# Feed-forward products of the plain pairs issued two at a time on TensorE

**Profile.** One profiled execution on the slowest core, in us unless ns is written; L12 is line 12 of the kernel. 1 busy time (PEld: TensorE's weight loads), 2 busy tenths in 40 slices (PEclk: granted clock), 3 DMA queues, 4 the chain that ended last, 5 costly groups with the idle time before them and its releaser, 6 DMA issues. The chain is left out here.

```text
span 1753.9 us, 27631 instructions
## 1 busy us (share of the span) xinstructions
PE 1732.4 (99%) x9074; PEld 1475.8 (84%) x9074; DVE 1264.0 (72%) x2517; ACT 1011.6 (58%) x1963; POOL 1037.5 (59%) x686
## 2 busy tenths in 40 slices
PE   9999999999999999999999999999999999999997
PEld 8878888888888888888898788888887898888887
DVE  7279889877799888813363888897878998887034
ACT  4555887843476776722244558877445676766223
POOL 5446679654436777754434466895543367777542
PEclk9999999999999999999999999999999999999998
DMA  5323221223232323243323343122332332322332
GB/s 180 99 90 126 84 76 61 71 86 96 97 120 97 121 97 117 77 128 100 97 80 103 97 119 91 59 70 65 99 102 96 101 117 98 120 97 97 120 102 67
DMA packets 51558, 171.82 MB, mean 98 GB/s; under 512 B 6368, under 2 KB 8672, under 8 KB 51424
## 3 DMA queue, kind: packets, MB, share of 16 engines
q1 hardware_dynamic: 50560, 168.84, 29.6%
q10 hardware_dynamic: 864, 1.28, 0.3%
HBM read 162.76 MB, written 2.10 MB: 94 GB/s over the span
## 5 line engine op out<-in xcount | busy, mean ns | idle before, releaser
L699 POOL TENSOR_TENSOR sb_wl<-sb_wraw,sb_wh 128x1024 fp32r<-128x1024 f32 x205 | 498.1, 2434 | 486.9 <-ACT sb_wh L862 475.3
L862 ACT ACTIVATE sb_wh<-sb_wraw 128x1024 fp32r<-128x1024 f32 x199 | 210.3, 1058 | 262.5 <-PE banks L1316 151.6
L1314 PE MATMUL banks<-sb_x_both,sb_wh 128*128 128x512 f32 (+1 forms) x672 | 267.9, 399 | 5.9 <-DVE sb_u L2447 3.6
L1316 PE MATMUL banks<-sb_x_both,sb_wl 128*128 128x512 f32 (+1 forms) x672 | 253.3, 377 | 0.0
L1315 PE MATMUL banks<-sb_x_both,sb_wh 128*128 128x512 f32 (+1 forms) x672 | 252.6, 376 | 0.0
L1757 PE MATMUL banks<-sb_t_both,sb_wh 128*128 128x512 f32 x640 | 174.7, 394 | 0.0
L2039 DVE TENSOR_TENSOR sb_u<-sb_u,banks 128x512 f32<-128x512 f32 x31 | 21.3, 687 | 186.6 <-PE banks L1316 186.6
L1314 PEld LDWEIGHTS banks<-sb_x_both,sb_wh 128*128 128x128 f32 x672 | 127.0, 189 | 27.5 <-issue 7.9
L1316 PEld LDWEIGHTS banks<-sb_x_both,sb_wl 128*128 128x128 f32 x672 | 126.5, 188 | 24.2
L1936 DVE SCALAR_TENSOR_TENSOR banks<-sb_hconv,sb_par,banks 128x512 f32<-128x512 f32 x192 | 142.7, 743 | 0.5
L1314 PE MATMUL banks<-sb_hh,sb_wh 128*128 128x512 f32 (+1 forms) x374 | 142.3, 380 | 0.1
(11 more groups left out here) (397 smaller groups left out, 4620.7 us busy)
## 6 DMA issues: line engine op xcount, KB each, us to landing
sb_wraw<-in_weights SPq DMA_DIRECT2D x256, 512.0 KB, 3.5
sb_wraw2a<-in_weights SPq DMA_DIRECT2D x24, 512.0 KB, 3.5
sb_wraw2b<-in_weights SPq DMA_DIRECT2D x24, 512.0 KB, 4.4
sb_u<-in_x SPq DMA_DIRECT2D x8, 256.0 KB, 7.2
sb_q_raw<-sb_qn_t SPq DMA_DIRECT2D x16, 128.0 KB, 2.2
sb_k_raw<-sb_kn_t SPq DMA_DIRECT2D x16, 128.0 KB, 2.3
out<-sb_u SPq DMA_DIRECT2D x16, 128.0 KB, 1.9
sb_q_raw<-sb_qr_t SPq DMA_DIRECT2D x16, 64.0 KB, 2.0
```

Source lines behind the costliest of these rows:

```text
L699: nc.gpsimd.tensor_tensor(wl[:, t % WS, :], wraw[:, t % 2, :], wh[:, t % WS, :].bitcast(F32), ALU.subtract).then_inc(lo_ready, 1)
L862: nc.scalar.activation(wh[:, t % WS, :], wraw[:, t % 2, :], ACT.Copy).then_inc(hi_ready, 1)
L1314: nc.tensor.matmul(out, wh_, xh_, start=start, stop=False, skip_group_check=onto)
L1316: return nc.tensor.matmul(out, wl_, xh_, start=False, stop=stop, skip_group_check=onto)
```

**Starting point.**

| | us |
|---|---|
| time, median of 3 runs (lowest to highest) | 1756.84 (1755.76 to 1757.09) |
| time of the profiled execution | 1755.99 |
| its span in the profile | 1753.9 |
| TensorE matmuls busy | 1732.4 (99%) |
| TensorE weight loads busy (overlap the matmuls) | 1475.8 (84%) |
| VectorE busy | 1264.0 (72%) |
| GpSimd busy | 1037.5 (59%) |
| ScalarE busy | 1011.6 (58%) |
| wide matmuls of the plain pairs, line 1757 (1120) | 174.7 + 131.0 |

**Reference program.**

```python
f_gate, f_up = jnp.split(x @ w_ffn_in, 2, axis=-1)
ffn = (jax.nn.silu(f_gate) * f_up) @ w_ffn_out
ple = jax.nn.sigmoid(x @ w_ple_gate) * (p_i @ w_ple_proj)
return layer_norm(ALPHA * x + ffn + ple, ln2_g, ln2_b)
```

**Patch.** The unit function is cut into the weights' wait (low_weights), the wait for the bank and earlier products (room), a wide run and a narrow run. For plain pairs, s3 is taken together with s4 of the pair before (j > NG), and a12 with a22: both wide runs, then both narrow runs. The wide run waits for the high weights only, the narrow run for the low ones. The other engines' lists are as before.

```diff
@@ -1706,11 +1706,15 @@
                         pe.wait_ge(r_low, layer + 1)
                     project(T_R + 2 + c, first, xh, xl, DK, [R_BANKS[1][c]], waits=c == 0)
 
-                def unit(i):
+                def place(i):
+
+                    kind, j = FFN_UNITS[i]
+                    return {"a12": B_BANK, "s3": E_BANK, "a22": E_BANK}.get(kind, A_BANK[j % 2])
+
+                def low_weights(i):
 
                     kind, j = FFN_UNITS[i]
                     at = layer * NS + j
-                    source, k0, token = PRODUCT[kind]
                     if kind in ("a12", "a22"):
                         arrived(T_S + TILE_UNIT_AT[(kind, j)], first)
                     elif kind == "a11":
@@ -1719,8 +1723,11 @@
                         pe.wait_ge(s3_low, layer * (NS - POOL_SUM) + (j - POOL_SUM + 1))
                     else:
                         pe.wait_ge(unit_low, layer * NLOW + (LOW_UNIT_AT[(kind, j)] + 1))
-                    if j == 0 and source == "t":
-                        pe.wait_ge(t_low, layer * 4 + (T_LOWS.index(k0) + 1))
+
+                def room(i):
+
+                    kind, j = FFN_UNITS[i]
+                    at = layer * NS + j
                     if kind == "a11" and j == 1:
                         pe.wait_ge(ffn_s, layer * NR + NR)
                     elif kind == "a11" and j >= NG + 2:
@@ -1745,23 +1752,46 @@
                         pe.wait_ge(m7_copied, at + 1)
                     elif kind == "s1":
                         pe.wait_ge(u2_copied, at + 1)
-                    bank = {"a12": B_BANK, "s3": E_BANK, "a22": E_BANK}.get(kind, A_BANK[j % 2])
-                    onto = kind not in ("a11", "a12", "s3")
+
+                def wide(i):
+
+                    kind, j = FFN_UNITS[i]
+                    source, k0, token = PRODUCT[kind]
+                    pe.wait_ge(unit_high, layer * NU + (i + 1))
+                    room(i)
+                    for k in range(KH):
+                        both = (x_both[:, :, k0 + k, token:token + HALF] if source == "x" else
+                                t_both[:, k0, k].rearrange("p w t -> p (w t)"))
+                        out = psum[:, place(i), :]
+                        if source == "x":
+                            out = out.rearrange("p (w t) -> p w t", w=2)
+                        nc.tensor.matmul(out, ring(wh, i)[:, k * P:k * P + P], both,
+                                         start=k == 0 and kind in ("a11", "a12", "s3"), stop=False, skip_group_check=True)
+
+                def narrow(i):
+
+                    kind, j = FFN_UNITS[i]
+                    source, k0, token = PRODUCT[kind]
+                    low_weights(i)
+                    for k in range(KH):
+                        tok_h = xh[:, k0 + k, token:token + HALF] if source == "x" else t_hi[:, k0, k]
+                        last = nc.tensor.matmul(psum[:, place(i), 0:HALF], ring(wl, i)[:, k * P:k * P + P], tok_h,
+                                                start=False, stop=k == KH - 1, skip_group_check=True)
+                    last.then_inc(unit_used, 1)
+
+                def unit(i):
+
+                    kind, j = FFN_UNITS[i]
+                    source, k0, token = PRODUCT[kind]
                     if j >= NG:
-                        for k in range(KH):
-                            both = (x_both[:, :, k0 + k, token:token + HALF] if source == "x" else
-                                    t_both[:, k0, k].rearrange("p w t -> p (w t)"))
-                            out = psum[:, bank, :]
-                            if source == "x":
-                                out = out.rearrange("p (w t) -> p w t", w=2)
-                            nc.tensor.matmul(out, ring(wh, i)[:, k * P:k * P + P], both,
-                                             start=k == 0 and not onto, stop=False, skip_group_check=True)
-                        for k in range(KH):
-                            tok_h = xh[:, k0 + k, token:token + HALF] if source == "x" else t_hi[:, k0, k]
-                            last = nc.tensor.matmul(psum[:, bank, 0:HALF], ring(wl, i)[:, k * P:k * P + P], tok_h,
-                                                    start=False, stop=k == KH - 1, skip_group_check=True)
-                        last.then_inc(unit_used, 1)
+                        wide(i)
+                        narrow(i)
                         return
+                    bank, onto = place(i), kind not in ("a11", "a12", "s3")
+                    low_weights(i)
+                    if j == 0 and source == "t":
+                        pe.wait_ge(t_low, layer * 4 + (T_LOWS.index(k0) + 1))
+                    room(i)
                     for k in range(KH):
                         if source == "x":
                             tok_h, tok_l = xh[:, k0 + k, token:token + HALF], xl[:, k0 + k, token:token + HALF]
@@ -1772,8 +1802,14 @@
                                      k == 0 and not onto, k == KH - 1, onto)
                     last.then_inc(unit_used, 1)
 
-                for i in range(NU - 1):
-                    unit(i)
+                for i, (kind, j) in enumerate(FFN_UNITS[:NU - 1]):
+                    if (kind == "s3" and j > NG) or (kind == "a12" and j >= NG):
+                        wide(i)
+                        wide(i + 1)
+                        narrow(i)
+                        narrow(i + 1)
+                    elif not ((kind == "s4" and j >= NG) or (kind == "a22" and j >= NG)):
+                        unit(i)
                 pe.sem_inc(tile_used, 2 * NS)
                 for j in range(DK):
                     pe.wait_ge(u_ready, layer * 16 + (DK + j + 1))
```

**Estimate beforehand.** TensorE, busy 50.00 of 50.00 us, was taken to set the end of the changed stage, with VectorE's order without slack. A 0.65 us stall plus 0.15 us, 38 x 0.80 = 30 us on 1756.8, gave about 1787 us, range 1776 to 1797.

**Outcome.** New time over old: 1.0196, so slower.

The changed kernel takes 1790.62 us (median of 4 runs, 1789.64 to 1791.44), the kernel before 1756.96 us in the same comparison: a ratio of 1.0196, 95% interval 1.0183 to 1.0208. The change costs 33.7 us.

What follows compares the result with a forecast made beforehand.

Steps and rivals of the forecast that it cites:

- No gain from fewer width switches: On TensorE, pairing wide and narrow runs removes no price of switching widths, as none is seen.
- the even steps of the runs: On TensorE, wide run 0.93 us and narrow run 0.47 us are four even steps each, within rounding.
- Later waits for low weights: On TensorE, waiting later for low weights gains nothing, as it never idles in the stage changed.
- 38 x 0.80 = 30 us: At s4, a 0.65 us stall and some 0.15 us more, in 19 pairs in each of two layers.
- The 0.15 us allowed for the signal and the weight load: Before s4, an estimated 0.15 us on top of the stall, for signal and weight load that can no longer hide.
- The place of the stall: At s4, waiting for the second c22 sum, shifted 0.93 us to 611.48, while its wide run is due at 610.83.
- the margin of s4: Before s4 in the kernel before, 0.75 us from the second c22 sum's end (610.55) to s4's start (611.30).

**Why the prediction was right, and where it missed.**

- **The main cause.** Pairing delays the end of the first unit of each pair by 0.93 us (one wide run), while the other engines still work through fixed lists in which that end is an early step. After a12 VectorE works 4.66 us without a pause before s4 may start, so TensorE, which in the kernel before never idled in this stretch, loses 0.36 us at a11 in 36 pairs and 0.51 us at s4 in 38 pairs: 32 of the measured 33.7 us. With two VectorE operations and one GpSimd operation moved so that the lists fit the new order, and TensorE's paired order left as it was, the kernel took 1756.55 us against 1756.77 us before (ratio 0.9999, 0.999 to 1.0009).
- **No gain from fewer width switches: right.** The prediction read from the even steps of the runs that a switch costs nothing. Two paired units took 2.80 us, two single ones 2 x 1.40 us, and the paired order freed of its waits was no faster than the kernel before. Later waits for low weights gained nothing either, as TensorE had not been waiting there.
- **The size: right.** Forecast were 38 x 0.80 = 30 us and 1787 us (1776 to 1797); measured were 0.87 us in a pair with both gaps (36 of the 38) and 1790.62 us. The 0.15 us allowed for the signal and the weight load shows as 0.16 us (the c22 sum ends at 614.68, s4 starts at 614.84). Not in the sum were the 0.06 to 0.08 us by which a wide run after a gap is longer.
- **The place of the stall: partly wrong.** The prediction put it all at s4. The same VectorE chain has an earlier customer: a11 waits for the low part of the hidden values, the fourth operation of that chain. In the changed kernel a11 lost 0.28 us and its restart 0.08, and s4, due later for that, lost only 0.45 and 0.06. The sum came out near the forecast since both waits hang on the same shift: what TensorE loses at a11 it need not lose at s4. Moving that one operation ahead of c11 put a11 back to 1.40 us after s1 and took 11.8 us off (1778.8 us).
- **What the prediction overlooked: the late end of s3.** It took only a12's end to matter. With s3 and s4 alone taken together the kernel took 1767.03 us, 10.5 us more than before: ScalarE copied the product of s3 later and so made the next high weights later, GpSimd's list waited for those, and VectorE waited 0.19 us for a sum by GpSimd at c21, an operation ahead of the second c22 sum. That used up the margin of s4. With one GpSimd operation moved, the same pairing took 1758.4 us. In the full change this path is hidden behind the late a12; once that was repaired by the two VectorE moves, 12 us remained (1768.5 us), and moving one GpSimd operation took them away.
- **In-order lists carry the delay.** In the changed kernel VectorE stands idle for 1.42 us at c11 and does the split of the s4 weights only at 610.83, behind c11; with that split placed ahead of c11 it ran in that idle time. The Trainium skill, "Perfetto Trace Analysis", section Tensor Engine Instruction, calls the execution queues of ScalarE, VectorE and GpSimd strictly first in, first out; the trace agrees, with those 1.42 us in which nothing overtook the waiting sum.

**What to carry to other kernels.**

When work on the busiest engine is regrouped, ask for each unit how much later its end comes, and follow that end through the ordered lists of the other engines to every wait that hangs on it, not only to the nearest; the margin at each (here 0.75 us before s4, against a shift of 0.93 us and a start 0.47 us earlier) gives the stall before anything is run. A second path can hide behind the first, so a repair of the first is worth less than its stall. And read from the steps between starts whether the switch that a regrouping saves costs anything at all: here it was nothing.

**What the runs showed of the hardware that was not expected.**

- Matmul busy time rose by 17.6 us (1732.4 to 1750.0) while TensorE did the same work and waited more: a stalled pipeline shows only part of its gap as idle, and the first wide matmuls after a wait reach 473 ns where the median is 396. The count of matmuls in a fixed stretch (262 against 286) or the busy time of weight loads tells the loss.
- Where two engines' signals to a wait end 0.02 us apart, the releaser named can be the harmless one: 10.7 us in 36 waits were put down to ScalarE's weights. Moving one VectorE operation removed the wait, and a11 then started 0.15 us before the ScalarE operation named had ended.
